# Attention of a hybrid diffusion step: the next head's projection in chunks inside this head's blocks, and the modulation on GpSimd

**Profiler page.** The page is one execution under the profiler, slowest core; times in us unless marked ns, Lnnn a source line. Parts: engine busy times, 40 slices in busy tenths (PEclk is TensorE's granted clock), DMA queues, the critical chain, the costliest instruction groups (busy, mean ns, idle before and its releaser), DMA issues. The chain is left out here.

```text
span 3407.7 us, 59738 instructions
## 1 busy us (share of the span) xinstructions
PE 3198.3 (94%) x23872; PEld 3079.0 (90%) x23872; DVE 1274.5 (37%) x2812; ACT 830.8 (24%) x1961; POOL 287.4 (8%) x396
## 2 busy tenths in 40 slices
PE   6999999988989999999999999779999999999994
PEld 3888888888879999999999999669999999999994
DVE  5887777778655222122212221673100010001002
ACT  3555555556221111111111111431111111111111
POOL 2000000000210000100001000310001001000102
PEclk8999999999989999999999999879999999999997
DMA  6011111112548888788878888678868887887773
GB/s 222 27 53 53 53 52 46 47 47 65 179 155 311 307 300 294 261 301 301 304 247 306 305 299 192 169 245 275 283 230 292 287 276 242 290 288 264 252 264 124
DMA packets 427008, 724.99 MB, mean 213 GB/s; under 512 B 22277, under 2 KB 346278, under 8 KB 426822
## 3 DMA queue, kind: packets, MB, share of 16 engines
q1 hardware_dynamic: 404452, 672.55, 57.2%
q0 software_dynamic: 15200, 38.94, 4.9%
q10 hardware_dynamic: 7298, 12.73, 1.3%
HBM read 675.91 MB, written 48.26 MB: 213 GB/s over the span
## 5 line engine op out<-in xcount | busy, mean ns | idle before, releaser
L1833 PE MATMUL bank<-ex_xT,ring 128*128 128x144 f32 x11264 | 1392.8, 287 | 16.3 <-DVE ex_xT L1917 8.4
L1833 PEld LDWEIGHTS bank<-ex_xT,ring 128*128 128x128 f32 x11264 | 1386.1, 191 | 24.1 <-issue 14.8
L1855 PE MATMUL bank<-ex_hid,ring 128*128 128x144 f32 x5632 | 700.2, 286 | 0.0
L1855 PEld LDWEIGHTS bank<-ex_hid,ring 128*128 128x128 f32 x5632 | 693.0, 190 | 0.1
L1951 DVE TENSOR_TENSOR ex_hid<-ex_ge,bank 128x432 f32<-128x432 f32 (+1 forms) x128 | 72.5, 566 | 1178.1 <-PE bank L1833 1178.1
L1883 ACT ACTIVATE ex_ge<-bank 128x432 f32<-128x432 f32 (+1 forms) x128 | 64.0, 500 | 1156.5 <-PE bank L1833 1156.5
L1891 ACT ACTIVATE ex_yT<-bank,modc 128x128 f32<-128x128 f32 x256 | 95.2, 372 | 767.4 <-PE bank L1855 767.4
L725 PE MATMUL bank<-qk 128*128 128x384 f32 (+1 forms) x800 | 178.6, 359 | 59.8 <-ACT P L830 42.8
L725 PEld LDWEIGHTS bank<-qk 128*128 128x128 f32 x800 | 138.9, 195 | 81.8 <-ACT P L830 62.6
L690 PE MATMUL bank<-whh,hTh 128*128 128x384 f32 x576 | 202.1, 351 | 8.0 <-DVE whl L980 8.0
L1970 DVE TENSOR_SCALAR ex_yeC<-bank,valC 128x128 f32<-128x128 f32 x32 | 11.2, 351 | 515.4 <-PE bank L1871 515.4
(11 more groups left out here) (296 smaller groups left out, 2974.4 us busy)
## 6 DMA issues: line engine op xcount, KB each, us to landing
ring<-in_expert_w_gate SPq DMA_DIRECT2D x96, 1536.0 KB, 8.7
ring<-in_expert_w_up SPq DMA_DIRECT2D x96, 1536.0 KB, 12.4
ring<-in_expert_w_down SPq DMA_DIRECT2D x96, 1536.0 KB, 12.4
ring<-in_expert_w_gate SPq DMA_DIRECT2D x32, 1024.0 KB, 6.2
ring<-in_expert_w_up SPq DMA_DIRECT2D x32, 1024.0 KB, 8.7
ring<-in_expert_w_down SPq DMA_DIRECT2D x32, 1024.0 KB, 18.5
ex_wm<-in_w_mod SPq DMA_DIRECT2D x16, 1536.0 KB, 10.5
wraw<-in_attn_wqkv SPq DMA_DIRECT2D x64, 192.0 KB, 3.3
```

Source lines behind the costliest of these rows:

```text
L1833: last = nc.tensor.matmul(bank[:, banks[j % 2], f * CAP:(f + 1) * CAP], wv[:, c, f * P:(f + 1) * P], xT[:, c], start=(c == 0), stop=(c == ...
L1855: last = nc.tensor.matmul(bank[:, YB[m // 3], (m % 3) * CAP:(m % 3 + 1) * CAP], wv[:, q, m * P:(m + 1) * P], hid[:, f], start=(f == 0), st ...
```

**Old kernel.**

| | before |
|---|---|
| profiled execution | 3409.59 us |
| its span in the trace | 3407.7 us |
| TensorE granted clock, mean | 0.973 of full speed |
| PE / DVE / ACT / POOL busy in the span | 3198.3 / 1274.5 / 830.8 / 287.4 us |
| one head, 263 to 360 us: PE / DVE / ACT / POOL busy | 89.07 / 73.60 / 52.17 / 0.00 of 97 us |
| first projection matmul starts; last row maximum of the last head starts | 72.4 us; 839.9 us |

**Reference program.**

```
q, k, v = jnp.split(h @ w, 3, axis=-1)                 # per head: q, k in two halves of 64, v of 128
qs, ks_ = apply_axial_rope(qs, cos, sin), apply_axial_rope(ks_, cos, sin)
k_all = jnp.concatenate([ks_, kc], axis=1)             # 1024 latent keys + 128 cached
...
s = jnp.einsum('bqhcd,bkhcd->bhcqk', qi, k)            # c = the two halves
p = jax.nn.softmax(s, axis=-1)
a = p[:, :, 0] - lam * p[:, :, 1]
o = jnp.einsum('bhqk,bkhe->bqhe', a, v)
...
m = jax.nn.silu(cvec) @ w + b                          # modulation, for c and for c_ctx: 6 x 1024 columns
```

**Modification.** The first head's projection stands alone. Then come seven phases: phase h holds the blocks of head h, and in each block the four chunks of six matmuls of one projection tile of head h+1 (`part`). The last head's blocks stand alone, in the old order. k and V get two buffers by the head's parity, q has one; P0 has two buffers in place of three. Bank 7 belongs to the projection, bank 0 is shared by the scores and `turn`, bank 6 by the transposes and the products with V. Scores wait for `low` of the next head's preceding tile (`lo_ok`). The weights of head h+2 are split at the end of phase h. The modulation is computed on GpSimd, from one buffer of 512 columns, with the product and the sum in instructions of their own. Cut to its core:

```
 # VectorE, before, per head
-for t in range(LT):
-    rotate(h, t)
-    modulate(h, t)
-    low(h, t)
-low(h, LT)
-for n in range(TT + 1):
-    ...
 # scores, after
+pe.wait_ge(S["exp_done"], 2 * TT * h + 2 * n + s + 1)
+if s == 0 and (more or n == 0):
+    pe.wait_ge(S["lo_ok"], NR * h + NR + n)
 # TensorE, after
+def part(h, t, i):
+    if i == 0:
+        pe.wait_ge(S["v_done"], TT * h + t)
+    qkv(h, t, 7, CHUNK * i, CHUNK * i + CHUNK)
+def turn_next(h, i):
+    if i < TT:
+        pe.wait_ge(S["exp_done"], 2 * TT * h + 2 * i + 3)
+    if i:
+        pe.wait_ge(S["lo_ok"], NR * h + NR + i)
+    turn(h + 1, i, 0)
+def phase(h, par, more):
+    part(h + 1, 0, 1)
+    scores(h, 0, 0, par, True)
+    part(h + 1, 0, 2)
+    scores(h, 0, 1, par, True)
+    part(h + 1, 0, 3)
+    turn_next(h, 0)
+    for n in range(1, TT):
+        scores(h, n, 0, par, True)
+        scores(h, n, 1, par, True)
+        turn_a_next(h, n - 1, 0)
+        part(h + 1, n, 0)
+        turn_a_next(h, n - 1, 1)
+        part(h + 1, n, 1)
+        turn_next(h, n)
+        turn_a_next(h, n - 1, 2)
+        part(h + 1, n, 2)
+        if n < LAST:
+            times_v_next(h, n - 1, par)
+        part(h + 1, n, 3)
+        if n == LAST:
+            times_v_next(h, n - 1, par)
+    turn_next(h, TT)
+    sums(h)
+    turn_a_next(h, LAST, 0)
+    if more:
+        part(h + 2, 0, 0)
+    times_v_next(h, LAST, par)
 # ScalarE, after
+def phase(h, par, more):
+    for n in range(TT):
+        if n:
+            values(h + 1, n - 1, 7, 1 - par)
+            aT_out(h, n - 1, 0)
+        exp(h, n, 0, P0[:, n % 2])
+        if n:
+            aT_out(h, n - 1, 1)
+        exp(h, n, 1, P0[:, n % 2])
+        if n:
+            aT_out(h, n - 1, 2)
+        high(h + 1, n, 0, 1 - par)
+        if n == LAST and more:
+            for i in range(3):
+                split_high(h + 2, i)
+        if 1 <= n < LAST:
+            o_out_of(h, n - 1, 6)
+    values(h + 1, LAST, 7, 1 - par)
+    o_out_of(h, LAST - 1, 6)
+    high(h + 1, TT, 0, 1 - par)
+    aT_out(h, LAST, 0)
+    if more:
+        split_high(h + 2, 3)
+    o_out_of(h, LAST, 6)
 # VectorE, after
+def phase(h, par, more):
+    for n in range(TT):
+        if n:
+            rotate(h + 1, n - 1, 7)
+        row_max(h, n, 0)
+        row_max(h, n, 1)
+        difference(h, n, P0[:, n % 2])
+        if n == LAST and more:
+            split_low(h + 2, 0)
+        low(h + 1, n, 0, 1 - par)
+        if n == LAST and more:
+            split_low(h + 2, 1)
+            split_low(h + 2, 2)
+    rotate(h + 1, LAST, 7)
+    low(h + 1, TT, 0, 1 - par)
+    if more:
+        split_low(h + 2, 3)
+    mod_columns(h)
 # GpSimd, after
+for h in range(H):
+    pool.wait_ge(S["modcol_mm"], h + 1)
+    for c in range(DC):
+        pool.wait_ge(S["wmA_in"], 16 * DC * h + 16 * c + 16)
+        if c:
+            pool.wait_ge(S["wmA_used"], DC * h + c)
+            nc.gpsimd.tensor_scalar(wmS[:], wmA[:], silu[:, 0, c:c + 1], None, ALU.mult)
+            nc.gpsimd.tensor_scalar(wmA[:], wmA[:], silu[:, 1, c:c + 1], None, ALU.mult
+                                    ).then_inc(S["wmA_step"], 1)
+            pool.wait_ge(S["wmA_step"], (DC - 1) * h + c)
+            nc.gpsimd.tensor_tensor(acc[:, 0], acc[:, 0], wmS[:], ALU.add)
+            nc.gpsimd.tensor_tensor(acc[:, 1], acc[:, 1], wmA[:], ALU.add).then_inc(S["wmA_used"], 1)
+        else:
+            ...
 # before the phases, on all engines: nine tiles and turns of head 0, then
 # the split of head 1's weights; then
+with pe.Fori(0, LEFT // 2) as i:
+    phase(i * 2, 0, True)
+    phase(i * 2 + 1, 1, True)
+phase(H - 2, 0, False)
```

More of the change, by code:

```diff
@@ L569, in attention @@
                 MA = 4 * D // H
+                KW = KEYS + N_CTX
                 off = wraw_end
@@ L572, in attention, with q_and_k @@
                 whl, off = sb("whl", [P, DC, 3 * VD], off, F32R)
-                wmA, off = sb("wmA", [P, 2, MA], off)
+                QW = 2 * N_TOK
+                qk_at = off
+                qk, off = sb("qk", [P, 2 * QW + 4 * KW], off, F32R)
+                q = qk[:, 0:2 * QW].rearrange("p (s m n) -> p s m n", s=2, m=2)
+                k = qk[:, 2 * QW:2 * QW + 4 * KW].rearrange("p (b s n) -> p b s n", b=2, s=2)
+                def q_and_k(par, n, half, t):
+                    x = q[half, n, 0, t * P:(t + 1) * P]
+                    apart = 2 * QW + KW * (2 * par + n) + P - QW * n
+                    return bass.AP(x.tensor, x.offset, [list(x.ap[0]), [apart, 2], [1, P]])
+                wmA, off = sb("wmA", [P, MA], off)
+                wmS, off = sb("wmS", [P, MA], off)
                 acc, off = sb("acc", [P, 2, MA], off)
-                qk, off = sb("qk", [P, 2, 3, KEYS + N_CTX], off, F32R)
-                V, off = sb("V", [P, 10, VD], off)
+                V, off = sb("V", [P, 2, 10, VD], off)
                 kc, off = sb("kc", [P, VD], off)
@@ L589, in attention @@
                 assert off <= nc.sbuf_usable_end, off
+                P0_last = [P0[:, 0], P0[:, 1], sb("P0c", [P, KEYS], qk_at + 4 * 2 * QW)[0][:]]
                 S = {}
-                for n in ("kc_in vc_in qkv_mm v_done rot_done rot_T S_mm hi_ok lo_ok "
+                for n in ("kc_in vc_in qkv_mm w_free v_done rot_done rot_T S_mm hi_ok lo_ok "
                           "mx_done exp_done comb_step a_done aT_mm PT_ok pv_mm o_evac wmA_used "
-                          "modcol_mm modc_done rope_part w_hi w_lo wo_hi wo_lo").split():
+                          "wmA_in wmA_step modcol_mm modc_done rope_part w_hi w_lo wo_hi wo_lo").split():
                     S[n] = sem(st, "at_" + n)
@@ L597, in attention @@
                 NRAW = 4 * 2 * 3 * VD // D
-                wmA_in = [sem(st, f"at_wmA_in{i}") for i in range(2)]
                 block = st.enter_context(nc.Block())
                 LAST = TT - 1
+                LEFT = H - 2
                 V_CUT = 4
-                CUTS = (12, 18)
+                CHUNK = 6
                 NT_A = 3 * LT + 1
                 NR = TT + 1
+                SUMS = 4
                 wmodA = a["w_mod"][0].rearrange("(c p) n -> p c n", p=P)[:, :, 2 * D:]
@@ L615, in load_kc, with load_vc, load_wmA, load_mod @@
                         sp.dma_start(kc[:], kcd[:, bass.ds(h * VD, VD)]).then_inc(S["kc_in"], 16)
[L617 to L623, removed]
+                    def load_vc(h, par):
+                        sp.dma_start(V[:, par, LT], vcd[:, bass.ds(h * VD, VD)]).then_inc(S["vc_in"], 16)
+                    def load_wmA(h, c):
+                        sp.dma_start(wmA[:], wmodA[:, c, bass.ds(h * MA, MA)]).then_inc(S["wmA_in"], 16)
+                    def load_mod(h, more):
+                        for c in range(1, DC):
+                            sp.wait_ge(S["wmA_used"], DC * h + c)
+                            load_wmA(h, c)
+                        if more:
+                            sp.wait_ge(S["wmA_used"], DC * h + DC)
+                            load_wmA(h + 1, 0)
+                    def store_kv(h, par):
                         sp.wait_ge(S["rot_done"], TT * h + TT)
@@ L634, in store_o, with load_wo @@
                                          ).then_inc(o_out, 16)
+                    def load_wo(i):
+                        sp.dma_start(woraw[:, i % NRAW], a["attn_wo"][0, i * P:(i + 1) * P]).then_inc(wo_in[i], 16)
+                    def phase(h, par, more):
+                        if more:
+                            sp.wait_ge(S["w_lo"], 4 * h + 8)
+                            for i in range(4):
+                                load_w(sp, h + 2, i)
+                            sp.wait_ge(S["rot_T"], NR * h + NR + 1)
+                            load_kc(h + 2)
+                        load_mod(h, True)
+                        store_kv(h + 1, 1 - par)
+                        store_o(h)
+                        if more:
+                            load_vc(h + 2, par)
                     sp.sem_inc(kv_out, 1)
@@ L640, in _ @@
                     load_wmA(0, 0)
[L641 to L657, removed]
+                    load_vc(0, 0)
+                    load_vc(1, 1)
+                    sp.wait_ge(S["w_lo"], 4)
+                    for i in range(4):
+                        load_w(sp, 1, i)
+                    sp.wait_ge(S["rot_T"], 1)
+                    load_kc(1)
+                    store_kv(0, 0)
+                    with sp.Fori(0, LEFT // 2) as i:
+                        phase(i * 2, 0, True)
+                        phase(i * 2 + 1, 1, True)
                     sp.wait_ge(S["w_lo"], 4 * H)
@@ L678, in _, with qkv @@
                 def _(pe):
[L679 to L684, removed]
+                    def qkv(h, t, b, first=0, stop=3 * DC):
                         for n in range(first, stop):
                             c = n // 3
-                            if t == 0 and n % 6 == 0:
-                                pe.wait_ge(S["w_lo"], 4 * h + n // 6 + 1)
+                            if t == 0 and n % CHUNK == 0:
```

(183 more changed lines are left out.)

152 lines of the change are left out of this document (50 added, 102 removed).

**Forecast.** The prediction took a chain through ScalarE and VectorE, 10.3 us a block against TensorE's 8.9, to bound the folded blocks. It summed 3411 + 7 + 8 to about 3424 us, range 3385 to 3460.

**Outcome.** New time over old: 1.0167, so slower.

The changed kernel takes 3467.91 us (median of 4, 3466.44 to 3472.26) against 3411.19 us, a ratio of 1.0167 (95% interval 1.0153 to 1.0182): 57 us slower. Its profiled span is 3464.7 us, against 3407.7.

The account below looks back on a forecast made before the run.

Parts of the forecast that it names:

- 30 to 40 us of modulation a head: GpSimd's modulation work for each head, taken from 1.27 us for 512 columns; claimed to fit in the phase.
- The terms listed for the block: Steady folded block: ScalarE's copies and exponentials, VectorE's difference and low halves, then scores and transposes; put at 10.3 us.
- the 8: Last term, in us, of the forecast sum 3411 + 7 + 8; the prediction does not say what it covers.
- the contention: GpSimd's modulation may hold up VectorE's difference in each block: 0.2 us a block allowed, 11 us in all.
- A steady block: Folded block in a phase, set by a chain through ScalarE and VectorE: 10.3 us, against 10.2 us before; no gain.
- The ends of a phase: Three weight splits on VectorE ahead of the last rotation, which gates the next head: about 15 us, plus 10 for the first block.
- The unoverlapped first projection and the split behind it: First head's projection and last head's attention unoverlapped, with a longer weight split between: about 7 us more in all.
- VectorE's relief: VectorE loses 10.8 us a head in a stage bound by TensorE; claimed to be worth nothing.
- The rival: Low halves and splits fit in waits, block falls to 8.9 us: about 3340 us, half of it 3385; faster given 0.27.

**Why the prediction was right in direction and wrong in size.**

The main cause of the 57 us is the last head, which took 32 us more. It has no projection beside it and its blocks last 58 us in the old kernel, but the modulation, now on GpSimd, needs 8.6 to 10.6 us for a chunk: four instructions (1.56, 1.56, 1.26 and 1.26 us when undisturbed, 6.3 us on average) and then about 3 us for the next load into the single buffer. For the eight chunks that is 67 us, from 810 to 877 us. SyncE's queue holds the loads of attn_wo behind it, ScalarE waits 29.1 us for one of them, and TensorE 29.4 us for ScalarE. Two runs show it from two sides. With only the queue's order changed, 7 us came back, and TensorE waited 19.5 us for GpSimd's sum instead. With the modulation back on VectorE, with two buffers and the new order of loads, the last head fell from 90.5 to 64.2 us, and the kernel from 3467.9 to 3442.4 us. What no run tried is GpSimd with two buffers: in the last head its seven waits for a load add up to 21 us, so an estimate from these rows is 67 - 21 = 46 us of work, which would fit in the 58, though attn_wo would still stand behind it in the queue. How much of the loss is the engine and how much the single buffer is therefore open.

This is the step that failed: the prediction took "30 to 40 us of modulation a head" by one GpSimd row of 1.27 us and concluded that it "fits in the phase". The work measured up to 50 us a head, with the loads 67 us in the last head and 77 us in the phase from 420 us on, and the comparison was made with a phase of 97 us, never with the last head of 58 us, nor with what stands behind the modulation loads in SyncE's queue. That term was put at 0 and measured 29 us by the wait and 25.5 us by the run without it; without it the time lies inside the stated range of 3385 to 3460 us.

The rest of the prediction, point by point:

- The sum does not follow from its own terms. The terms listed for the block add up to 10.1 us and not 10.3; 3411 + 7 + 8 is 3426 and not 3424; and nothing shows where the 8 comes from, as the contention alone was put at 11 us and seven phases of 97 to 98 us against 97 at 0 to 7. With the terms as stated it would be 3429 to 3436 us, still inside the range and 32 us and more short.
- A steady block was put at 10.3 us, bound by the chain through ScalarE and VectorE, against 10.2 us for the old block and tile together. It measured 9.80 us. That the chain and not TensorE binds it was shown by leaving a third of the projection's matmuls out: the block stayed at 9.78 us. So the overlap gains 0.39 us a block (5.78 + 4.41 - 9.80), and seven such blocks 2.7 us a phase, which the phase's end takes back.
- The ends of a phase were put at 25 us and a phase at 97 to 98 us. The average of seven is 98.1 us (98.2 between the modulation columns of six). That it fits is luck in part: seven blocks of 9.80 us leave 29.5 us for the ends, 4.5 more than put, and the blocks took 3.5 less. With the last tile's rotation ahead of the weight splits the kernel took 3454.8 us, 13.1 us less than as changed, and a phase 96.7 us. The clock is a price which the sum did not have. After 3.2 us without work TensorE's 16 matmuls for the sums took 3.41 us at a granted clock of 0.50 (1.2 GHz), and without that wait 1.84 us at 1.00 (2.4 GHz). Over the seven phases the granted clock is 0.94, where the seven old heads show 0.99: about 80 us at the lower level against 14, by these means. But with the new order of the phase's end it is 0.94 too. No run held the clock, so how much of the 10 us that the seven phases lost to it is open.
- The unoverlapped first projection and the split behind it were put at 7 us; the stretch grew by 8.4 us.
- Contention with GpSimd was put at 0.2 us a block on VectorE's difference, 11 us. In the changed kernel that was not so: the difference measured 1423 ns on average against 1419, and two of 64 were longer. GpSimd's first product lost instead, 2178 ns on average, where it takes 1.56 us alone; 36 of the 56 began while a difference ran, and took 1.7 to 2.8 us, most about 2.5. In the kernel before with nothing but the modulation moved to GpSimd it was the other way: the difference took 1556 ns, and the kernel 3423.4 us, 10 us more. Which engine loses depends on who starts first. The Trainium skill says this in "SBUF — State Buffer", section "Who interferes with whom": a VectorE instruction with two SBUF inputs contends with a GpSimd instruction that reads SBUF, and issue order decides who blocks. These traces agree, and show how far: with the modulation on GpSimd in the kernel before, all eight differences that began 0.1 us behind a sum of GpSimd took 2.4 us, two that began 0.1 us behind a product 1.8, and thirteen that began 0.7 us or more into a product their usual 1.42 us.
- That VectorE's relief is worth nothing held: with the modulation back in VectorE's wait for the second exponential, the block stayed at 9.79 us, and the phases came to 98.8 us and not to less.
- The rival, a block that falls to TensorE's 8.9 us and a time of 3340 to 3385 us, did not come about.

About 5 us of the 57 lie behind the stage, in instructions that are the same in both kernels; the traces of the other kernels show 1 to 8 us there. No run looked for a cause.

**What to carry to other kernels.**

Work moved to a slower engine must be fitted to the shortest stretch that waits for it, here the last head of 58 us and not the phase of 97, and counted with its loads: a single buffer adds the load's 3 us to every chunk, here 21 of the last head's 67 us. Look too at what stands behind those loads in the same queue, since it inherits the slow engine's pace. Before overlapping a stage with another, sum the chain of the merged block: filling TensorE's waits gains only what the chain gives back, and new dependences on it can eat it up. Here the next scores started when the low parts of the next head's q and k were done, 1.4 us more of VectorE's work on the chain; no run took that dependence out.

**What the runs showed of the hardware.**

GpSimd took 1.56 us for a product of 512 float32 columns by a scalar and 1.26 us for a sum of two tiles of that size; VectorE does product and sum in one instruction of 0.744 us. A chunk costs GpSimd 5.6 us undisturbed and VectorE 1.5.

GpSimd's product stretched to 2.74 us when VectorE's difference of 1.42 us had started 0.1 us before it, in the changed kernel's last head:

```profile
843.34 1.42 DVE L1094 SCALAR_TENSOR_TENSOR P<-P,cneg,P 128x1152 f32<-128x1152 f32 x1
843.45 2.74 POOL L1024 TENSOR_SCALAR wmS<-wmA,silu 128x512 f32<-128x512 f32 x1 [2.82 <-DMA wmA<-in_w_mod]
```

The 1.18 us more are the difference's time less a little: the product seems to have stood still until the difference was done. The other way round, in the same head, a difference that began 0.1 us behind a sum took 2.39 us in place of 1.42:

```profile
830.05 1.27 POOL L1029 TENSOR_TENSOR acc<-acc,wmA 128x512 f32<-128x512 f32 x1
830.15 2.39 DVE L1094 SCALAR_TENSOR_TENSOR P0c<-P,cneg,P0c 128x1152 f32<-128x1152 f32 x1
```
